# A hybrid S5 / sparse-attention trunk on one core: moving the state-space and indexer work to other places in the mixer's schedule

## Chip, cores, metric

One core of a Trainium2 chip runs the whole program. The metric is the device time in microseconds (us) of one execution; lower is better. Everything is float32. Engines: PE (TensorE, matmuls), ACT (ScalarE), DVE (VectorE), POOL (GpSimd), SP (SyncE, here the queue that loads weights).

## The reference

Two layers; x is 256 tokens by 1024. Each layer is FFN, mixer, FFN, each with a residual and a layer norm:

```
x = LN(alpha*x + 0.5*SwiGLU_1(x))          # D_FF = 2816
x = LN(alpha*x + HybridMixer(x))
x = LN(alpha*x + 0.5*SwiGLU_2(x))

HybridMixer(x):
  u, q, k, v, qi, ki, wi, g_ssm, g_attn = split(x @ w_in)
  # branch A: 32 groups of 16 channels, 64 complex states each
  states = associative_scan(a_bar, u @ b_bar)          # h_t = a*h_{t-1} + B u_t
  y = gelu(real(states @ c) + d*u);  y_ssm = y * sigmoid(y @ w_glu)
  # branch B: the indexer picks 64 of 256 keys for each query
  score = sum_h wi_h * relu(qi_h . ki) * scale;  sel = top_k(score, 64), block-causal
  y_attn = softmax(q k[sel] / 8 + rel_bias) v[sel]     # 8 heads of 64
  merged = sigmoid(g_ssm)*(y_ssm @ w_branch0) + sigmoid(g_attn)*(y_attn @ w_branch1)
  return merged @ w_out
```

## The kernel before

**Weights.** PE multiplies in fp32r, in three products that together keep float32 precision: each weight tile is loaded by SP into one of `RAW = 4` buffers `raw`, cast by ACT to its high part `whi` (`split_hi`, L400), and DVE subtracts to get the low part `wlo` (`split_lo`, L1130), in rings of `RING = 8` tiles. SP loads tile s only when tile s-4 was split by DVE (L312), and ACT casts it only when PE is through with tile s-8 (L399). A tile is 128 x 1024. `splits(s, n)` handles n tiles in a row, on ACT and on DVE each in its own order of work. PE's `split_mm` (L700 to L702) is one product of three matmuls, and one tile gives six of them per half of the tokens: a step.

**The mixer.** The input projection has nine column blocks `c` (`PROJ`: u, idx, q, k, v, gs, gs, ga, ga), two token halves `t`, and four tiles `q`. PE goes through them in order, and `hooks(l, c, t, q)` puts the small work of both branches behind the step with these numbers:

- `TURN_AT`: `proj_transpose`, the transposes of u, idx, q, k
- `PAIR_IN`: `ssm_in(half)`, input products of the state-space layer. ACT copies them to `gates` (`bu_copy`)
- `IDX_AT`: `idx_scores(n)`, three batches of index scores, in the same PSUM banks as `ssm_in`'s results. ACT applies ReLU and the weights (`relu_read`), DVE sums them (`idx_add`)
- `OUT_AT`: `ssm_out(q)`, the readouts of the four quarters of the states
- from block `ATT_C = 6` on, behind every second step (position j = 0, 2, ..., 18), `attention(r)`: scores of head r, the transpose of head r-1's probabilities, the values of head r-2.

In these texts s+n is the n-th tile from `mix(l, MIX0 + RING)` on, as in the code. Tiles s+12 to s+15 are block 5, s+16 to s+19 block 6, s+20 to s+23 block 7, s+24 and s+25 the GLU's weights, s+26 to s+29 block 8.

**The state-space layer** runs in four quarters. DVE rotates quarter q of the input into a real recurrence (`ssm_turn`, L1248 to L1251, four instructions with two SBUF inputs each) and scans it (`ssm_scan`, L1259, two instructions); POOL rotates the states back (`rotate_back`, six instructions, L1677 to L1682) and makes the decay of the quarter after next (`make_decay`, two more); PE reads them out with `ssm_out`. `ssm_turn` and `ssm_scan` are called rotation and scan below, with the quarter's number.

**Selection.** DVE's `select(l, i)` takes eight maxima of the scores and replaces them, eight times over, for each half of the queries, and writes a mask. The scores of head 0 wait for both masks.

All the rest of the order is written out by hand in the `mixer` function of each engine. An engine runs its instructions in order, so one that waits holds everything behind it.

Of the kernel before, what the change touches and what calls it, by code (L numbers as in the profile page):

```python
# [50 lines left out]
RING = 8  # L51
# [11 lines left out]
MIX0 = FFN_Q  # L63
# [7 lines left out]
PEEL = 3  # L71
LOOP_I = (NC_UP - PEEL) // 2

PAIR_IN = [(2, 0, 0), (2, 0, 3)]
TURN_AT = [(1, 1, 1), (2, 0, 1), (3, 1, 3), (4, 0, 2)]
IDX_AT = [(2, 1, 0), (2, 1, 2), (3, 0, 2)]
OUT_AT = [(5, 1, 1), (6, 0, 1), (6, 1, 3), (7, 1, 1)]
ATT_C = 6
LAST_K = 3

# [13 lines left out]
def build(nc, A, out):  # L94
# [115 lines left out]
    S = {}  # L210
# [22 lines left out]
    def used(s):  # L233

        return START + s
# [69 lines left out]
    with block:  # L305
# [87 lines left out]
        def _(act):  # L393
# [196 lines left out]
            def mixer(l):  # L590
                s = mix(l, MIX0 + RING)
                splits(s)
                proj_read(l, 0, 1)
                proj_read(l, 1, 0)
                splits(s + 4, 2)
                pt_read(l, 0)
                proj_read(l, 1, 1)
                splits(s + 6, 2)
                bu_copy(l, 0)
                pt_read(l, 1)  # L600
                bu_copy(l, 1)
                proj_read(l, 2, 0)
                relu_read(l, 0)
                splits(s + 8, 2)
                proj_read(l, 2, 1)
                relu_read(l, 1)
                splits(s + 10, 2)
                proj_read(l, 3, 0)
                relu_read(l, 2)
                splits(s + 12)  # L610
                proj_read(l, 3, 1)
                pt_read(l, 2)
                pt_read(l, 3)
                load_bias(l, 0)
                load_bias(l, 1)
                proj_read(l, 4, 0)
                splits(s + 16)
                proj_read(l, 4, 1)
                proj_read(l, 5, 0)
                splits(s + 20)  # L620
                proj_read(l, 5, 1)

                def gelu(g):
                    cols = slice(2 * g, 2 * g + 2)
                    act.wait_ge(S["y_sum"], 2 * l + g + 1)
                    nc.scalar.activation(u_t[:, cols, :], u_t[:, cols, :], ACT.Gelu_apprx_tanh
                                         ).then_inc(S["gelu_done"], 1)
                    act.wait_ge(S["gelu_done"], 2 * l + g + 1)
                    nc.scalar.copy(y_h[:, cols, :], u_t[:, cols, :]).then_inc(S["yh_done"], 1)

                for j in range(20):
                    r = j // 2
                    if j % 2 == 0:
                        if 1 <= r < N_HEADS + 1:
                            prt_read(l, r - 1)
                        if r < N_HEADS:
                            exp_probs(l, r)
                        if 2 <= r:
                            att_out(l, r - 2)
                    if 4 <= j < 8:  # L640
                        splits(s + 20 + j, 1)
                    if 12 <= j < 16:
                        splits(s + 16 + j, 1)
                    if j % 4 == 3:
                        proj_read(l, ATT_C + j // 8, j // 4 % 2)
                    if j == 15:
                        gelu(0)
                        gelu(1)
                for g in range(2):
                    if g == 0:  # L650
                        act.wait_ge(S["gm_done"], l + 1)
                    else:
                        act.wait_ge(S["pe_used"], used(mix(l, GLU0 + GLU_Q)))
                    nc.scalar.activation(glu[:, 2 * g:2 * g + 2, :],
                                         ps[:, 6 + g, :].rearrange("p (k n) -> p k n", k=2), ACT.Tanh,
                                         scale=0.5).then_inc(S["tanh_done"], 1)
                for g in range(2):
                    act.wait_ge(S["glu_ready"], 2 * l + g + 1)
                    nc.scalar.mul(ys_h[:, 2 * g:2 * g + 2, :], glu[:, 2 * g:2 * g + 2, :], 0.5
                                  ).then_inc(S["ysh_done"], 1)  # L660
                splits(mix(l, GLU0 + RING), GLU_Q)
                for t in range(NT):
                    ya_hi(l, t)
                splits(mix(l, LAST0 + RING))
                proj_read(l, NPROJ - 1, 1)
                splits(mix(l, BRS0 + RING), BRANCH_Q)

                def m_hi(t):
                    act.wait_ge(S["mt_done"], NT * l + t + 1)
                    src = xt_view(1) if t == 0 else ps[:, 0:2, :].rearrange("p b (k n) -> p (b k) n", n=P)  # L670
                    nc.scalar.mul(xh[:, :, tok(t)], src, 0.5).then_inc(S["mh_done"], 1)

                m_hi(0)
                splits(mix(l, BRA0 + RING), 3)
                m_hi(1)
                splits(mix(l, BRA0 + RING + 3), 1)
                transition(3 * l + 2, mix(l, FFN2_0))
# [435 lines left out]
        def _(dve):  # L1113
# [20 lines left out]
            def splits(s, n=4):  # L1134
                for q in range(n):
                    split_lo(0, s + q)
# [181 lines left out]
            def mixer(l):  # L1318
# [2 lines left out]
                splits(s + 4)  # L1321
                ssm_turn(l, 0)
                ssm_scan(l, 0)
                ssm_turn(l, 1)
                idx_add(l, 0)
                ssm_scan(l, 1)
                splits(s + 8, 2)
                idx_add(l, 1)
                splits(s + 10, 2)
                idx_add(l, 2)  # L1330
                splits(s + 12)
                select(l, 0)
                select(l, 1)
                splits(s + 16)
                ssm_turn(l, 2)

                def gate_merge(t):
                    if t == 0:
# [8 lines left out]
                for j in range(20):  # L1347
                    r = j // 2
                    if j % 2 == 0:
                        if r < N_HEADS:  # L1350
                            att_logits(l, r)
                        if 1 <= r < N_HEADS + 1:
                            invert(l, r - 1)
                    if j == 1:
                        ssm_scan(l, 2)
                        splits(s + 20, 1)
                    if j == 3:
                        splits(s + 21, 3)
                    if j == 5:
                        ssm_turn(l, 3)  # L1360
                    if j == 7:
                        ssm_scan(l, 3)
                        splits(s + 24, 1)
                    if j == 9:
                        splits(s + 25, 2)
                    if j == 11:
                        splits(s + 27, 1)
                    if j == 13:
                        splits(s + 28, 1)
                        dve.wait_ge(S["y_used"], NQ * (l + 1))  # L1370
                        dve.wait_ge(S["d_landed"], 16 * (l + 1))
                        for q in range(NQ):
                            u = u_t[:, q, :].rearrange("p (c e) -> p e c", e=2)
                            ins = nc.vector.scalar_tensor_tensor(out=u, in0=u, scalar=d_col[:, q:q + 1],
                                                                 in1=ps[:, YB:YB + 2, q * HALF:(q + 1) * HALF],
                                                                 op0=ALU.mult, op1=ALU.add)
                            if q % 2 == 1:
                                ins.then_inc(S["y_sum"], 1)
                    if j == 15:
                        splits(s + 29, 2)  # L1380
                    if j == 17:
                        for g in range(2):
                            dve.wait_ge(S["yh_done"], 2 * l + g + 1)
                            k = slice(2 * g, 2 * g + 2)
                            nc.vector.tensor_tensor(y_l[:, k, :], u_t[:, k, :], f32(y_h[:, k, :]), ALU.subtract
                                                    ).then_inc(S["y_split"], 1)
                        splits(s + 31, 1)
# [71 lines left out]
        def _(pool):  # L1459
# [224 lines left out]
            def states(l):  # L1684

                pool.wait_ge(S["tok_ready"], ready(3 * l + 1))
                zero = spare[:, 2:3].to_broadcast([P, 16]).rearrange("p (b v r) -> p b v r", b=2, v=2)
                op(h_st[:, :, :, :, 0], zero, zero, ALU.mult)
                make_decay(l, 0)
                make_decay(l, 1)  # L1690
                pool.wait_ge(S["split_done"], used(mix(l, MIX0 + RING + 16)))
                for q in range(NQ):
                    rotate_back(l, q)
                    if q + 2 < NQ:
                        make_decay(l, q + 2)
# [52 lines left out]
```

## Time and profile before

| | us |
|---|---|
| median of three runs (1172.55 to 1174.14) | 1173.84 |
| the profiled execution | 1174.14 |
| its span, first to last instruction | 1172.2 |
| PE busy in the span | 1147.5 (98%) |
| DVE / ACT / POOL busy | 763.9 / 556.7 / 405.8 |
| granted TensorE clock, mean | 0.993 of 2.4 GHz |

The first mixer takes the span from about 205 to 390 us, the second from about 785 to 965; both run the same instructions, with a fixed offset of 577.4 us (POOL's first rotation back starts at 260.72 and at 838.12). A row of a timeline gives the start, the time, and in brackets how long the engine sat idle before it and what ended that. Durations of matmuls are those of a pipeline: a matmul of 512 columns is shown with 0.39 us at full clock, but the next one begins 0.23 us later.

### The profile page before, as it was taken

How to read it: one execution, taken by the hardware profiler on the slowest of the kernel's cores; microseconds unless marked ns; L12 is line 12 of the kernel's file. 1: busy time of each engine (PE TensorE's matmuls, PEld its weight loads, DVE VectorE, ACT ScalarE, POOL GpSimd, SP SyncE). 2: the span in 40 equal slices, each digit the busy share in tenths (PEclk: the TensorE clock that was granted, in tenths of full speed). 3: DMA queues.
4: the chain of work that ended last, by engine and by line, in shares of the span. 5: the costliest groups of instructions: out<-in, count | busy, mean ns of one | idle time of the engine just before them, and what ended most of it. 6: DMA issues, size and time to landing. Idle time of an engine off the chain costs nothing.

```text
span 1172.2 us, 17704 instructions
## 1 busy us (share of the span) xinstructions
PE 1147.5 (98%) x5932; PEld 934.0 (80%) x5932; DVE 763.9 (65%) x1086; ACT 556.7 (47%) x795; POOL 405.8 (35%) x567
## 2 busy tenths in 40 slices
PE   8999999999999999999999999999999999999997
PEld 6888878877777788888788888887877778888885
DVE  5657746789747865675486555477896478645544
ACT  5545433574554454454245445336745535544430
POOL 2889885117600278997700000010374001000001
PEclk9999999999999999999999999999999999999999
DMA  8766653743526576666357575535454365757540
GB/s 261 229 210 196 216 175 106 224 131 112 174 73 216 177 207 204 186 218 211 117 175 231 169 245 187 191 93 187 157 165 127 121 204 164 226 185 232 189 152 36
DMA packets 158720, 207.50 MB, mean 177 GB/s; under 512 B 13145, under 2 KB 107673, under 8 KB 158657
## 3 DMA queue, kind: packets, MB, share of 16 engines
q1 hardware_dynamic: 154928, 201.70, 54.1%
q10 hardware_dynamic: 2704, 3.36, 1.0%
q0 software_dynamic: 1024, 1.61, 0.8%
q8 instruction: 37, 0.61, 0.2%
q14 instruction: 27, 0.21, 0.1%
HBM read 205.56 MB, written 1.06 MB: 176 GB/s over the span
## 4 chain that ended last, share of the span: by engine, by line
PE 82%; DVE 7%; ACT 4%; issue 3%; DMA 3%; SPq 0%; POOLq 0%; POOL 0%; DVEq 0%; ACTq 0%
PE ps L700 25%; PE ps L702 25%; PE ps L701 25%; DVE wlo L1130 4%; PE ps L727 2%; DMA raw<-in_w_in 1%; DVE score L1287 1%; PE ps L942 1%; ACT whi L400 1%; DMA raw<-in_ffn_w_up 1%; PE ps L717 1%; PE ps L894 1%; PE ps L963 1%; DMA raw<-in_w_branch 1%; PE ps L953 0%
## 5 line engine op out<-in xcount | busy, mean ns | idle before, releaser
L1130 DVE TENSOR_TENSOR wlo<-raw,whi 128x1024 fp32r<-128x1024 f32 (+1 forms) x372 | 484.1, 1319 | 193.3 <-ACT whi L400 179.8
L400 ACT CAST whi<-raw 128x1024 fp32r<-128x1024 f32 (+1 forms) x372 | 385.4, 1044 | 290.8 <-PE ps L702 231.0
L700 PE MATMUL ps<-whi,xh 128*128 128x512 f32 (+1 forms) x1056 | 420.9, 399 | 4.9 <-DVE wlo L1130 4.4
L702 PE MATMUL ps<-whi,xl 128*128 128x512 f32 (+1 forms) x1056 | 411.7, 390 | 0.0
L701 PE MATMUL ps<-wlo,xh 128*128 128x512 f32 (+1 forms) x1056 | 411.0, 389 | 0.0
L700 PEld LDWEIGHTS ps<-whi,xh 128*128 128x128 f32 x1056 | 199.8, 189 | 50.3 <-DVE wlo L1130 9.9
L702 PEld LDWEIGHTS ps<-whi,xl 128*128 128x128 f32 x1056 | 199.6, 189 | 41.9
L701 PEld LDWEIGHTS ps<-wlo,xh 128*128 128x128 f32 x1056 | 199.8, 189 | 37.5
L1492 POOL TENSOR_TENSOR rstd<-var_eps,cst 128x1 f32<-128x1 f32 x12 | 18.2, 1517 | 562.3 <-DVE var_eps L1177 562.3
L700 PE MATMUL ps<-whi,hh 128*128 128x512 f32 x352 | 141.3, 401 | 0.0
L702 PE MATMUL ps<-whi,hl 128*128 128x512 f32 x352 | 138.9, 395 | 0.0
L701 PE MATMUL ps<-wlo,hh 128*128 128x512 f32 x352 | 138.8, 394 | 0.0
L423 ACT ACTIVATE silu<-ps 128x256 f32<-128x256 f32 x88 | 33.2, 380 | 138.1 <-PE ps L702 137.5
L1158 DVE SCALAR_TENSOR_TENSOR h<-silu,ps 128x256 f32<-128x256 f32 x88 | 36.5, 417 | 94.8 <-ACT silu L423 94.8
L702 PEld LDWEIGHTS ps<-whi,hl 128*128 128x128 f32 x352 | 66.3, 188 | 15.6
L700 PEld LDWEIGHTS ps<-whi,hh 128*128 128x128 f32 x352 | 66.3, 188 | 14.6
L701 PEld LDWEIGHTS ps<-wlo,hh 128*128 128x128 f32 x352 | 66.4, 189 | 14.4
L1677 POOL TENSOR_TENSOR h_st<-tab_c,gates 128x512 f32<-128x512 f32 x8 | 13.9, 1731 | 117.0 <-DVE wlo L1130 90.9
L1468 POOL TENSOR_TENSOR small<-small 128x16 f32<-128x16 f32 x102 | 40.2, 394 | 7.9
L1172 DVE SCALAR_TENSOR_TENSOR x<-x,ps 128x512 f32<-128x512 f32 x24 | 16.5, 687 | 24.8 <-PE ps L702 24.6
L1468 POOL TENSOR_TENSOR b_bar<-tab_s,small 128x512 f32<-128x512 f32 (+5 forms) x32 | 32.6, 1018 | 0.0
L1148 DVE TENSOR_TENSOR hl<-ps,hh 128x512 f32 (+1 forms) x44 | 30.1, 683 | 0.1
(185 smaller groups left out, 1110.5 us busy)
## 6 DMA issues: line engine op xcount, KB each, us to landing
raw<-in_ffn_w_up SPq DMA_DIRECT2D x352, 256.0 KB, 4.0
raw<-in_ffn_w_down SPq DMA_DIRECT2D x176, 256.0 KB, 3.0
raw<-in_w_in SPq DMA_DIRECT2D x128, 256.0 KB, 3.4
raw<-in_w_branch SPq DMA_DIRECT2D x32, 256.0 KB, 3.0
raw<-in_w_out SPq DMA_DIRECT2D x32, 256.0 KB, 4.7
bias_g<-bias_rows ACTq DMA_DIRECT2D x16, 192.0 KB, 3.8
raw<-in_w_in SPq DMA_DIRECT2D x16, 148.0 KB, 2.3
affine<-in_ln_g SPq DMA_DIRECT2D x4, 512.0 KB, 5.2
```

Source lines behind the costliest of these rows:

```text
L400: nc.scalar.copy(whi[:, s % RING, 0:w], raw[:, s % RAW, 0:w]).then_inc(S["hi_done"], 1)
L423: nc.scalar.activation(silu[:, t, :], ps[:, 2 * b + t, 0:CW], ACT.Silu).then_inc(S["silu_done"], 1)
L700: nc.tensor.matmul(o, ah, bh, start=start, stop=False)
L701: nc.tensor.matmul(o, ah, bl, start=False, stop=False)
L702: return nc.tensor.matmul(o, al, bh, start=False, stop=stop)
L727: ins = nc.tensor.transpose(ps[:, 4 + b, k * SEQ + i * P:k * SEQ + (i + 1) * P], h[:, b, i, k * P:(k + 1) * P], ident[:, :])
L1130: nc.vector.tensor_tensor(wlo[:, s % RING, 0:w], raw[:, s % RAW, 0:w], f32(whi[:, s % RING, 0:w]), ALU.subtract).then_inc(S["split_done"], 1)
L1148: nc.vector.tensor_tensor(hl[:, k, :], ps[:, 4 + b, :].rearrange("p (k n) -> p k n", k=2), f32(hh[:, k, :]), ALU.subtract).then_inc(S["h_s ...
L1158: nc.vector.scalar_tensor_tensor(out=h[:, b, t, :], in0=silu[:, t, :], scalar=0.5, in1=ps[:, 2 * b + t, CW:2 * CW], op0=ALU.mult, op1=ALU. ...
L1172: link(nc.vector.scalar_tensor_tensor(out=x[:, i, cols], in0=x[:, i, cols], scalar=ALPHA, in1=ps[:, ACC[i] + j, :], op0=ALU.mult, op1=ALU. ...
L1468: ins = nc.gpsimd.tensor_tensor(o, a, b, f)
L1492: nc.gpsimd.tensor_tensor(rstd[:, i, :], var_eps[:, i, :], cst[:, 0:1], ALU.pow).then_inc(S["rstd_ready"], 1)
```

## The change

Positions on PE move, ACT's and DVE's orders move with them, and POOL waits for something else before its first rotation back. No instruction is added or taken out.

- PE: `ssm_in(1)` one step later; the three batches of index scores two steps later (the third from (3,0,2) to (3,1,0)); readout 0 from block 5's second half to its first, readout 2 from position j = 7 to 9, readout 3 from 13 to 15.
- ACT: `proj_read(l, 2, 0)` ahead of `bu_copy(l, 1)`; GELU behind the copies and scalings of position 16 instead of ahead of them.
- DVE: rotation 1 and scan 1 from behind scan 0 to a place between the splits s+13 and s+14; rotation 2 from ahead of the first head's logits to position 1; most of what follows two positions later.
- POOL: the first rotation back waits for the third batch of index sums (`idx_added`) and not for the split of tile s+15.

```diff
--- before.py
+++ after.py
@@ -71,10 +71,10 @@
 PEEL = 3
 LOOP_I = (NC_UP - PEEL) // 2
 
-PAIR_IN = [(2, 0, 0), (2, 0, 3)]
+PAIR_IN = [(2, 0, 0), (2, 1, 0)]
 TURN_AT = [(1, 1, 1), (2, 0, 1), (3, 1, 3), (4, 0, 2)]
-IDX_AT = [(2, 1, 0), (2, 1, 2), (3, 0, 2)]
-OUT_AT = [(5, 1, 1), (6, 0, 1), (6, 1, 3), (7, 1, 1)]
+IDX_AT = [(2, 1, 2), (3, 0, 0), (3, 1, 0)]
+OUT_AT = [(5, 0, 1), (6, 0, 1), (7, 0, 1), (7, 1, 3)]
 ATT_C = 6
 LAST_K = 3
 
@@ -598,8 +598,8 @@
                 splits(s + 6, 2)
                 bu_copy(l, 0)
                 pt_read(l, 1)
+                proj_read(l, 2, 0)
                 bu_copy(l, 1)
-                proj_read(l, 2, 0)
                 relu_read(l, 0)
                 splits(s + 8, 2)
                 proj_read(l, 2, 1)
@@ -643,7 +643,7 @@
                         splits(s + 16 + j, 1)
                     if j % 4 == 3:
                         proj_read(l, ATT_C + j // 8, j // 4 % 2)
-                    if j == 15:
+                    if j == 16:
                         gelu(0)
                         gelu(1)
                 for g in range(2):
@@ -1321,18 +1321,18 @@
                 splits(s + 4)
                 ssm_turn(l, 0)
                 ssm_scan(l, 0)
-                ssm_turn(l, 1)
                 idx_add(l, 0)
-                ssm_scan(l, 1)
                 splits(s + 8, 2)
                 idx_add(l, 1)
                 splits(s + 10, 2)
                 idx_add(l, 2)
-                splits(s + 12)
+                splits(s + 12, 2)
+                ssm_turn(l, 1)
+                ssm_scan(l, 1)
+                splits(s + 14, 2)
                 select(l, 0)
                 select(l, 1)
                 splits(s + 16)
-                ssm_turn(l, 2)
 
                 def gate_merge(t):
                     if t == 0:
@@ -1352,21 +1352,22 @@
                         if 1 <= r < N_HEADS + 1:
                             invert(l, r - 1)
                     if j == 1:
+                        ssm_turn(l, 2)
+                    if j == 3:
                         ssm_scan(l, 2)
                         splits(s + 20, 1)
-                    if j == 3:
+                    if j == 5:
                         splits(s + 21, 3)
-                    if j == 5:
+                    if j == 7:
                         ssm_turn(l, 3)
-                    if j == 7:
+                    if j == 9:
                         ssm_scan(l, 3)
                         splits(s + 24, 1)
-                    if j == 9:
-                        splits(s + 25, 2)
                     if j == 11:
-                        splits(s + 27, 1)
+                        splits(s + 25, 3)
                     if j == 13:
-                        splits(s + 28, 1)
+                        splits(s + 28, 2)
+                    if j == 15:
                         dve.wait_ge(S["y_used"], NQ * (l + 1))
                         dve.wait_ge(S["d_landed"], 16 * (l + 1))
                         for q in range(NQ):
@@ -1376,8 +1377,7 @@
                                                                  op0=ALU.mult, op1=ALU.add)
                             if q % 2 == 1:
                                 ins.then_inc(S["y_sum"], 1)
-                    if j == 15:
-                        splits(s + 29, 2)
+                        splits(s + 30, 1)
                     if j == 17:
                         for g in range(2):
                             dve.wait_ge(S["yh_done"], 2 * l + g + 1)
@@ -1688,7 +1688,7 @@
                 op(h_st[:, :, :, :, 0], zero, zero, ALU.mult)
                 make_decay(l, 0)
                 make_decay(l, 1)
-                pool.wait_ge(S["split_done"], used(mix(l, MIX0 + RING + 16)))
+                pool.wait_ge(S["idx_added"], len(IDX_BATCH) * (l + 1))
                 for q in range(NQ):
                     rotate_back(l, q)
                     if q + 2 < NQ:
```

## Rows read from the trace of the kernel before

**Rows 1.** Engine totals of the page: busy us, share of the span, instructions.
```profile
PE 1147.5 (98%) x5932; PEld 934.0 (80%) x5932; DVE 763.9 (65%) x1086; ACT 556.7 (47%) x795; POOL 405.8 (35%) x567
```

**Rows 2.** Timeline of PE, both mixers: start, us, what, idle before and releaser.
```profile
238.95 0.73 PE L929 MATMUL ps<-ki_t,qi_t 32*128 32x128 f32 x16 [0.55 <-ACT gates L532]
...
277.60 1.08 PE L912 MATMUL ps<-h_st,c_t 128*32 128x128 f32 x32
...
282.91 0.48 PE L942 MATMUL ps<-k_t,q_t 64*128 64x128 f32 x2
...
291.98 0.55 PE L953 MATMUL ps<-ident,prob 128*128 128x128 f32 x3 [1.97 <-ACT prob L563]
...
330.69 0.49 PE L953 MATMUL ps<-ident,prob 128*128 128x128 f32 x3
...
336.33 0.95 PE L963 MATMUL ps<-v_sb,prob_t 128*128 128x64 f32 x6 [1.71 <-ACT ya L581]
...
339.75 0.41 PE L700 MATMUL ps<-y_hl,whi 128*128 128x256 f32 x1
...
868.55 0.55 PE L953 MATMUL ps<-ident,prob 128*128 128x128 f32 x3 [1.14 <-ACT prob L563]
```

**Rows 3.** One stretch: length; busy of PE, PEld, DVE, ACT, POOL; clock; DMA.
```profile
284.00:298.00 14.00, 12.03 (x74) 8.38 (x74) 13.01 (x22) 6.82 (x14) 8.28 (x5) 0.88 0.53 159
```

**Rows 4.** Timeline of ACT, both mixers.
```profile
251.20 0.59 ACT L492 COPY stg<-ps 128x512 f32<-128x512 f32 x1 [1.03 <-PE ps L702]
...
288.09 1.05 ACT L400 CAST whi<-raw 128x1024 fp32r<-128x1024 f32 x1 [2.17 <-DMA raw<-in_w_in]
...
291.74 0.19 ACT L563 ACTIVATION_READ_ACCUMULATOR prob<-prob,neg_max 128x1 f32 x1
...
331.62 1.28 ACT L626 ACT_TABLE_LOAD   x1
...
335.66 0.52 ACT L581 ACTIVATE ya<-ps,inv_sum 128x64 f32<-128x64 f32 x2
...
864.65 1.05 ACT L400 CAST whi<-raw 128x1024 fp32r<-128x1024 f32 x1 [1.11 <-DMA raw<-in_w_in]
```

**Rows 5.** Timeline of DVE, both mixers.
```profile
230.92 1.23 DVE L1248 TENSOR_TENSOR h_st<-gates,tab_s 128x1024 f32<-128x1024 f32 x1
...
234.77 2.34 DVE L1259 TENSOR_TENSOR_SCAN gates<-decay,gates 128x512 f32<-128x512 f32 x2
...
243.35 0.69 DVE L1266 TENSOR_TENSOR relu<-relu 128x512 f32<-128x512 f32 x1 [2.54 <-ACT relu L545]
...
254.49 0.69 DVE L1266 TENSOR_TENSOR relu<-relu 128x512 f32<-128x512 f32 x1 [1.82 <-ACT relu L545]
...
256.02 4.62 DVE L1130 TENSOR_TENSOR wlo<-raw,whi 128x1024 fp32r<-128x1024 f32 x4
...
275.27 0.99 DVE L1288 TENSOR_SCALAR mask<-score 128x256 bf16<-128x256 f32 x1
276.18 6.46 DVE L1130 TENSOR_TENSOR wlo<-raw,whi 128x1024 fp32r<-128x1024 f32 x4
...
292.04 6.35 DVE L1130 TENSOR_TENSOR wlo<-raw,whi 128x1024 fp32r<-128x1024 f32 x3
...
335.42 0.69 DVE L1385 TENSOR_TENSOR y_hl<-u_t,y_hl 128x512 fp32r<-128x512 f32 x1 [0.49 <-ACT y_hl L629]
...
853.62 6.46 DVE L1130 TENSOR_TENSOR wlo<-raw,whi 128x1024 fp32r<-128x1024 f32 x4
...
879.07 1.56 DVE L1250 TENSOR_TENSOR gates<-gates,h_st 128x512 f32<-128x512 f32 x1
```

**Rows 6.** Timeline of POOL, first mixer.
```profile
260.72 1.29 POOL L1677 TENSOR_TENSOR h_st<-tab_c,gates 128x512 f32<-128x512 f32 x1 [45.27 <-DVE wlo L1130]
...
276.19 2.26 POOL L1468 TENSOR_TENSOR h_st<-h_st,h_tmp 128x512 f32<-128x512 f32 x1
278.40 2.02 POOL L1468 TENSOR_TENSOR decay<-small,cst 128x512 f32<-128x512 f32 x1
```

## The prediction, made before the result was known

> **What bounds the kernel now.** I read the page's engine totals first: PE is busy 98% of the span [rows 1], so time can only be won or lost in the few places where PE waits, or where its clock is low. The timeline of PE comes next; through the first mixer it shows three stops [rows 2]: 0.55 us ahead of the index scores at 238.95, 1.97 us ahead of the first probability transpose at 291.98, and 1.71 us ahead of the attention values at 336.33. The second mixer is the same program 577.4 us later, with 1.14 us at 868.55. After the 1.97 us stop the granted clock of the stretch is 0.88 [rows 3]: part of it ran at the lower of the two levels (1.2 GHz).
>
> Each stop is then followed back. At 291.98 PE waits for the exponential on ACT. ACT had been waiting for a weight tile: its last cast before the exponential began at 288.09, 2.17 us after ACT was free, because the DMA landed late [rows 4]. SP's queue could issue that load only when DVE had split the tile that held the same buffer, at 276.18 + 6.46 = 282.64 [rows 5]. So the chain is DVE splits s+16 to s+19, DMA, cast, gate copy, table load, exponential, PE: from the last split to the end of the exponential (291.74 + 0.19 = 291.93) it takes 9.3 us and has no slack at all. The first of these splits has some: it ends near 277.4, and PE starts the tile one step ahead of 282.91, at 281.5, which is 4.1 us of slack. (A step is six matmuls, 1.4 us: three of them and a restart lie between the readout at 277.60 and 282.91.) What sets the time of these splits is the order of DVE: they stand behind both top-k selections.
>
> **The change, first half of the mixer.** PE: the second input product and the index scores go one and two steps later. Index scores 0 reached PE at 238.4 (238.95 less its wait); now two more steps lie ahead of it, so it runs at 241.1, and the 0.55 us wait is gone, as the copy that it waited for comes first. DVE: the sum of index batch 0 started 4.4 us behind its scores (243.35 against 238.95) [rows 2, 5]; now 245.5. In the kernel before, rotation 1 filled most of this gap; now DVE idles in it from 237.1 to 245.5, 8.4 us, where it idled 2.5. ACT's string from batch 0 to batch 2 had one idle spot of 1.03 us [rows 4], so of the 2.1 us shift 1.0 is left at batch 2: it begins at 255.5 in place of 254.49 and ends at 257.0.
>
> Behind it the DVE order is now: 2 splits, rotation 1, scan 1, 2 splits, both selections, 4 splits. Before it was 4 splits, selections, 4 splits. Without interference the pieces are: splits 1.15 each (4.62 for four), rotation 3.85 (230.92 to 234.77), scan 2.3 [rows 5]. That is 257.0 + 2.3 + 3.85 + 2.3 + 2.3 = 267.7, where before it was 256.02 + 4.62 = 260.6: the selections start 7.1 us later.
>
> **The wait on POOL** changes as well. Rotating back waited for the split at the end of that row of four (260.64; POOL began at 260.72 [rows 6]) and so ran beside the selections, where its instructions took 1.3 us and DVE's were not slowed. Now it waits for index batch 2 and starts at 257.0, beside splits, rotation 1 and scan 1. The price of that is in the trace: four splits beside POOL's last instructions take 6.46 instead of 4.62 us, and POOL's take 2.26 and 2.02 instead of 1.3; three splits take 6.35, or 2.1 each against 1.15, so a DVE instruction waits 0.97 us for each POOL instruction that gets in between; in the rotation a half-size add takes 1.56 against 0.69 [rows 5, 6]. The two alternate, one by one. No row has a scan beside POOL. The Trainium skill (SBUF — State Buffer, § Who interferes with whom) has a rule for this: a DVE instruction with two SBUF inputs and a GpSimd instruction that reads SBUF shut each other out for the whole instruction; by it the scan is held as well and the term below is 7.8, and if the scan were free it would be 5.8. From 257.0 DVE has 10 instructions (2 splits, 4 of the rotation, 2 scans, 2 splits) and POOL has 6 + 2, then the next rotation's. (Behind POOL's wait are queued only its own rotations and decays; PE's readouts wait for them, the first at 271.3 at its new place, and rotation 0 ends at 269.) I count 8 full waits, 8 x 0.97 = 7.8 us, taking the scan like the rotation, the nearest rows: both read two SBUF tensors. If the scan is free it is 2 less, 5.8; with no interference at all it is 0.
>
> So the selections start at 267.7 + 7.8 = 275.5. They took 15.6 us (260.64 to 276.26); POOL is done before the second mask, which took 0.99 beside it, so I take 15.0: 290.5. First split at 291.6, fourth at 295.1 (no POOL beside them now). PE would want the first tile at 280.9: it stops there for some 10 us, part of it already one tile earlier: splits s+14 and s+15 come at 274 and 275.5, their DMA and cast let ACT do the copy that PE's next pass needs only near 280.5, some 4 us late. These earlier stops don't add, as DVE doesn't wait for PE there; the last decides.
>
> From the fourth split to its partner's cast it was 5.45 us in the first mixer (282.64 to 288.09) and 4.57 in the second (860.08 to 864.65) [rows 4, 5]. I take 4.6. From this cast to the end of the exponential 3.84. So 295.1 + 4.6 + 3.84 = 303.5, against 291.93: **+11.6 us**. PE itself, restarted at 291.6, needs four passes of work and some low clock, and comes at 301.5 at the latest, so it waits for the exponential again. In the second mixer the exponential was 0.8 earlier before (868.55 is 291.11 in the first one's time): **+12.4**. The low-clock stretch behind this stop is there before and after and cancels.
>
> **Second half.** Rotation 2 is now behind the first logits, not ahead. That makes the logits 3.85 us earlier against DVE, but the exponential hangs on the DMA, so this is worth 0. The splits that went later on DVE (s+20 to s+29) and the two readouts moved later (positions 9 and 15) have 1 to 3 us to spare when I lay the same durations behind 303.5: the tightest are the logits of head 7, behind the split s+29, with 1 us. Cover is a whole step of PE between logits and transpose; if it is gone, a stop of 1 to 2 us follows. The readouts are the same PE work at other places: 0.
>
> **GELU.** Before, ACT did the table load and four passes (331.62 on) ahead of the last copy of probabilities, and PE waited until 336.33, then ran at low clock up to the gate product at 339.75, 9.06 us behind the transpose at 330.69 [rows 2, 4]. Now the copy and one output scaling (0.5 us each) go first, table load at 1.7 us behind the transpose; up to the end of DVE's split of the result it takes 336.11 - 331.62 = 4.5 [rows 4, 5]. The gate product can start at 6.2; PE is there at 5.7. A 0.5 us wait remains. 9.06 - 6.2 = 2.9, and 0.2 of slow matmuls in the gate product: **-3.1 us**, per mixer.
>
> **The sum** is +11.6 + 12.4 - 2 x 3.1 = +17.8. The profiled execution took 1174.14, so 1191.9; it is 0.3 above the median of 1173.84, hence 1191.6. Differences under 0.2% (2.3 us) can't be told from none.
>
> **Rivals.** (a) The interference on DVE is smaller than counted. Scan free: 3.8 less over both mixers, 1187.8. None at all: 15.6 less, +2.2, so 1176.0. For it speaks only that no row shows the new pairing; against it each row where both engines run. (b) Faster: the selections' delay is taken up by slack, so that only the gains show. This decides at DVE's splits s+16 to s+19: were the last one at 278.8 or before, the exponential would meet PE, and both mixers would win the stop and its low clock (1.97 + 1.7, 1.14 + 1.7), the 0.55 and 3.1 of the GELU: -13.8, 1160. Against it: DVE's order puts 6.15 us of rotation and scan ahead of these splits and the chain behind them had no slack; even with no interference the last split comes at 287.3. It needs a mistake in my reading of the order. (c) No change: the loss in the first half is as large as the GELU's gain, 3.1 per mixer; that is (a) at its end with 1 us less, 1174. (d) More than counted: the logits come late again behind the splits moved to positions 5, 11 and 13, one stop of 1 to 2 us with low clock (1.7) per mixer, and the DMA takes the 5.45 of the first mixer: +4 to +8, 1196 to 1199.
>
> **Chances.** The forecast, 1186 to 1196, scan held or free: 0.66. (a) with most of the interference absent, 1177 to 1186: 0.12. (d): 0.10. (c): 0.05. (b): 0.07. Faster 0.07, same 0.05, slower 0.88. The range that leaves out no more than 2 in 10 takes the upper part of (a) and the lower part of (d): 1179 to 1197.
>
> **What would show it.** The DVE timeline: an idle spot of 8 us ahead of the sum of batch 0, splits and rotation 1 stretched (2.1 us where 1.15, scan 2.1 per pass where 1.15), the selections starting 15 us later. POOL's rotation near 2.1 us per instruction from 257. PE stopped by DVE's split ahead of the tile at 281, for 4 us or more, by an ACT copy one pass earlier, and by the exponential near 303. The 1.71 stop by the output scaling gone, a short one ahead of the gate product. I am wrong if the selections start before 268, if POOL and DVE don't stretch each other, or if PE's stop at that tile is absent.

## The result, and the profile after

| | before | changed |
|---|---|---|
| median of four runs, us | 1173.19 | 1192.98 |
| lowest to highest | 1171.86 to 1174.14 | 1191.81 to 1193.24 |
| profiled execution | 1174.14 | 1190.59 |

The changed kernel is slower: ratio 1.0168, 95% interval 1.015 to 1.0185, which is 17.6 to 21.7 us. Measured again beside the last experiments, the same pair gave 1.0203 (1.0185 to 1.022), with medians of 1193.12 for the changed kernel and 1169.92 for the one before; the kernel before was 2 to 3 us faster in the later runs, the changed one was not. Three single executions in the experiments (1263 and 2297 us of the kernel before, 1894 us of e6_pool_only) were slow ones, and the medians here leave them out.

First PE. The timeline of the changed kernel through both mixers: the stops that are new, what ended them, and the transposes to measure from. Left out are stops that both kernels have: ahead of the first input products (1.18 us at 227.72 in the kernel before, 0.65 at 227.83 in the changed one), and 0.2 to 0.8 us behind the attention. The stops in the second mixer's block 5 are the same as in the first within 0.02 us.

```profile
273.53 0.50 PE L700 MATMUL ps<-whi,xh 128*128 128x512 f32 x1 [0.81 <-DVE wlo L1130]
...
275.75 0.50 PE L700 MATMUL ps<-whi,xh 128*128 128x512 f32 x1 [0.55 <-DVE wlo L1130]
...
280.58 0.80 PE L700 MATMUL ps<-whi,xh 128*128 128x512 f32 x1 [3.17 <-ACT v_sb L503]
...
291.62 0.77 PE L700 MATMUL ps<-whi,xh 128*128 128x512 f32 x1 [3.90 <-DVE wlo L1130]
...
304.70 0.55 PE L953 MATMUL ps<-ident,prob 128*128 128x128 f32 x3 [0.41 <-ACT prob L563]
...
307.91 0.49 PE L942 MATMUL ps<-k_t,q_t 64*128 64x128 f32 x2
...
341.81 0.49 PE L953 MATMUL ps<-ident,prob 128*128 128x128 f32 x3
...
348.51 0.38 PE L700 MATMUL ps<-y_hl,whi 128*128 128x256 f32 x1 [0.72 <-DVE y_hl L1385]
...
876.28 0.77 PE L700 MATMUL ps<-whi,xh 128*128 128x512 f32 x1 [5.32 <-DVE wlo L1130]
...
888.78 0.55 PE L953 MATMUL ps<-ident,prob 128*128 128x128 f32 x3 [0.24 <-ACT prob L563]
...
932.90 0.39 PE L700 MATMUL ps<-y_hl,whi 128*128 128x256 f32 x1 [1.01 <-DVE y_hl L1385]
```

Against [rows 2]: the 0.55 us ahead of the index scores is gone. Three new stops lie in block 5 (0.81 and 0.55 for DVE's splits, 3.17 for the copy that ACT makes behind a late cast), one of 3.90 at the first tile of block 6 (5.32 in the second mixer), and the transpose of the first probabilities comes at 304.70 where it was 291.98. The 1.71 us ahead of the last attention values is gone, and 0.72 (1.01 in the second mixer) stands ahead of the gate product instead.

DVE says why. Its timeline, with the same columns:

```profile
234.95 2.34 DVE L1259 TENSOR_TENSOR_SCAN gates<-decay,gates 128x512 f32<-128x512 f32 x2
245.50 0.69 DVE L1266 TENSOR_TENSOR relu<-relu 128x512 f32<-128x512 f32 x1 [8.20 <-ACT relu L545]
...
257.08 3.46 DVE L1130 TENSOR_TENSOR wlo<-raw,whi 128x1024 fp32r<-128x1024 f32 x2
...
264.94 1.68 DVE L1250 TENSOR_TENSOR gates<-gates,h_st 128x512 f32<-128x512 f32 x1
...
268.35 4.01 DVE L1259 TENSOR_TENSOR_SCAN gates<-decay,gates 128x512 f32<-128x512 f32 x2
272.28 3.42 DVE L1130 TENSOR_TENSOR wlo<-raw,whi 128x1024 fp32r<-128x1024 f32 x2
...
290.04 0.29 DVE L1288 TENSOR_SCALAR mask<-score 128x256 bf16<-128x256 f32 x1
290.25 4.62 DVE L1130 TENSOR_TENSOR wlo<-raw,whi 128x1024 fp32r<-128x1024 f32 x4
...
874.91 4.63 DVE L1130 TENSOR_TENSOR wlo<-raw,whi 128x1024 fp32r<-128x1024 f32 x4
```

DVE idles 8.20 us ahead of the sum of index batch 0, where it idled 2.54 [rows 5]. From 257.08 on, DVE's instructions are stretched: two splits take 3.46 (4.62 for four before), a rotation's half-size add 1.68 for 0.69, the two scans 4.01 for 2.34. The selections begin at 272.28 + 3.42 = 275.70 and end at 290.33. The first split of block 6 ends near 291.5, and PE goes on at 291.62. Behind them the four splits run unhindered, 4.62. POOL in the same stretch:

```profile
257.24 2.22 POOL L1677 TENSOR_TENSOR h_st<-tab_c,gates 128x512 f32<-128x512 f32 x1 [41.16 <-DVE score L1275]
...
278.19 1.26 POOL L1680 TENSOR_TENSOR h_st<-tab_s,gates 128x512 f32<-128x512 f32 x1
```

Beside DVE's two-input instructions the first of POOL's takes 2.22 us; beside the selection one takes 1.26, where it was 1.29 before [rows 6].

ACT has the last link, from the casts of block 7 to the exponential, and the late logits of head 7:

```profile
294.68 1.04 ACT L400 CAST whi<-raw 128x1024 fp32r<-128x1024 f32 x1 [13.66 <-DMA raw<-in_w_in]
...
300.81 1.05 ACT L400 CAST whi<-raw 128x1024 fp32r<-128x1024 f32 x1 [0.82 <-DMA raw<-in_w_in]
301.76 0.59 ACT L510 ACTIVATE gates<-ps 128x512 f32<-128x512 f32 x1
...
304.46 0.19 ACT L563 ACTIVATION_READ_ACCUMULATOR prob<-prob,neg_max 128x1 f32 x1
...
339.39 0.40 ACT L563 ACTIVATE prob<-prob,neg_max 128x128 f32<-128x128 f32 x1 [1.79 <-DVE neg_max L1302]
...
343.96 1.28 ACT L626 ACT_TABLE_LOAD   x1
...
884.89 1.05 ACT L400 CAST whi<-raw 128x1024 fp32r<-128x1024 f32 x1 [0.26 <-DMA raw<-in_w_in]
```

And the granted clock of PE, by stretches (length, busy of PE, PEld, DVE, ACT, POOL, clock, DMA share and GB/s):

```profile
284.00:291.00 7.00, 3.72 (x17) 2.72 (x15) 6.45 (x33) 0.00 (x0) 0.00 (x0) 0.96 0.00 0
291.00:298.00 7.00, 6.38 (x15) 4.14 (x16) 4.89 (x11) 1.42 (x2) 0.00 (x0) 0.50 0.74 230
298.00:305.00 7.00, 6.59 (x53) 4.58 (x52) 3.86 (x9) 5.54 (x9) 0.00 (x0) 0.81 0.22 78
305.00:312.00 7.00, 7.00 (x38) 5.42 (x37) 6.09 (x15) 3.79 (x14) 4.42 (x3) 1.00 0.46 135
```

For the balance, PE's transposes of x mark the ends of the stages. Four of them in the kernel before, at the start and just behind the end of mixer 1 and of mixer 2:

```profile
212.86 1.04 PE L717 MATMUL ps<-ident,x 128*128 128x128 f32 x8
...
395.42 1.03 PE L717 MATMUL ps<-ident,x 128*128 128x128 f32 x8
...
789.90 1.03 PE L717 MATMUL ps<-ident,x 128*128 128x128 f32 x8
...
971.83 1.03 PE L717 MATMUL ps<-ident,x 128*128 128x128 f32 x8
```

and in the changed kernel:

```profile
213.49 1.04 PE L717 MATMUL ps<-ident,x 128*128 128x128 f32 x8
...
403.81 1.03 PE L717 MATMUL ps<-ident,x 128*128 128x128 f32 x8
...
797.82 1.03 PE L717 MATMUL ps<-ident,x 128*128 128x128 f32 x8
...
988.27 1.03 PE L717 MATMUL ps<-ident,x 128*128 128x128 f32 x8
```

The differences are 0.63, 8.39, 7.92 and 16.44. Mixer 1 lost 7.76, the FFNs between won 0.47, mixer 2 lost 8.52; with the 0.63 ahead of the first mixer (loads at the start) this is the difference of the two profiled executions, 16.45. Nothing outside the mixers counts. Within a mixer, at the first probability transpose the loss is 304.70 - 291.98 - 0.63 = 12.1 and 888.78 - 868.55 - 7.92 = 12.3, and the second half wins 4.3 and 3.8 back.

### The profile page after: what moved, and what is told of

It reads as the page before. It is cut to its first block, busy times and chain, and to the rows that moved or that the text cites. A ratio compares the mean times of both kernels' runs of the same rounds, so it can differ in the third digit from the quotient of the medians.

```text
span 1188.6 us, 17704 instructions
## 1 busy us (share of the span) xinstructions
PE 1152.4 (97%) x5932; PEld 935.1 (79%) x5932; DVE 772.9 (65%) x1086; ACT 556.6 (47%) x795; POOL 418.5 (35%) x567
## 4 chain that ended last, share of the span: by engine, by line
PE 76%; DVE 11%; ACT 5%; issue 4%; DMA 3%; SPq 0%; POOLq 0%; POOL 0%; DVEq 0%; ACTq 0%
PE ps L700 24%; PE ps L702 23%; PE ps L701 23%; DVE wlo L1130 5%; ACT whi L400 2%; PE ps L727 2%; DMA raw<-in_w_in 1%; DVE score L1287 1%; DVE gates L1259 1%; DMA raw<-in_ffn_w_up 1%; PE ps L717 1%; ACT relu L545 1%; PE ps L894 1%; DMA raw<-in_w_branch 1%; DVE gates L1249 1%
## 5 line engine op out<-in xcount | busy, mean ns | idle before, releaser
L1677 POOL TENSOR_TENSOR h_st<-tab_c,gates 128x512 f32<-128x512 f32 x8 | 17.5, 2185 | 141.3 <-DVE score L1275 82.6
```

Source lines behind the costliest of these rows:

```text
L1677: nc.gpsimd.tensor_tensor(h_re, co, g_re, ALU.mult)
```

## The experiments

Each is an edit of the kernel before or of the changed one. Medians in us; the ratio is to the kernel before in the same job, with its 95% interval.

| run | edit of | median | before | ratio |
|---|---|---|---|---|
| e1_gelu_back | changed | 1195.80 | 1170.75 | 1.0212 (1.0188 to 1.0237) |
| e2_gelu_only | before | 1166.22 | 1170.75 | 0.9970 (0.9953 to 0.9986) |
| e3_pool_waits_split | changed | 1181.83 | 1170.75 | 1.0097 (1.0073 to 1.0122) |
| e4_rotation1_early | changed | 1173.89 | 1170.75 | 1.0027 (1.0016 to 1.0038) |
| e5_both_back | changed | 1169.70 | 1170.29 | 1.0004 (0.9989 to 1.0019) |
| e6_pool_only | before | 1173.95 | 1170.29 | 1.0044 (1.0025 to 1.0063) |
| e7_casts_late | before | 1166.88 | 1170.29 | 0.9980 (0.9968 to 0.9992) |
| e8_gelu_and_casts | before | 1163.14 | 1170.29 | 0.9952 (0.9936 to 0.9969) |
| e9_readout2_later | before | 1164.76 | 1169.92 | 0.9955 (0.9941 to 0.9968) |
| e10_four_stops | before | 1162.33 | 1169.92 | 0.9935 (0.9920 to 0.9951) |
| e11_after_casts_late | changed | 1188.88 | 1169.92 | 1.0150 (1.0127 to 1.0173) |
| e12_after_again | changed, no edit | 1193.12 | 1169.92 | 1.0203 (1.0185 to 1.0220) |

Where an edit of the changed kernel is compared with it, I take 1193.1, its median both times that it ran (1192.98 and 1193.12). It did not run in the same jobs as e1 to e5, and the kernel before differed by up to 3.3 us from job to job (1169.92 to 1173.19), so a difference of less than that, as in e1, decides nothing by itself.

### POOL's wait: e3_pool_waits_split

```diff
-                pool.wait_ge(S["idx_added"], len(IDX_BATCH) * (l + 1))
+                pool.wait_ge(S["split_done"], used(mix(l, MIX0 + RING + 16)))
```

> The changed kernel, but POOL's first rotation back waits for the split of tile s+15 as in the kernel before, so that it runs beside the selections. Theory A (the interference of POOL and DVE costs 7.8 us of the selections' delay): selections start near 268 in place of 275.6, splits s+16 to s+19 end near 289.6 in place of 294.9, exponential near 298.5 in place of 304.7; readout 0 then waits some 4 us for its states, and the low clock behind the exponential is back (+1.7 per mixer): 8 to 9 us faster than the changed kernel in all, about 1184. Rival (interference is absorbed by PE's low clock and the DMA, the order of DVE alone makes the loss): within 2 us of the changed kernel.

11.3 us faster than the changed kernel. DVE and PE in the first mixer:

```profile
257.11 2.35 DVE L1130 TENSOR_TENSOR wlo<-raw,whi 128x1024 fp32r<-128x1024 f32 x2
...
263.22 2.34 DVE L1259 TENSOR_TENSOR_SCAN gates<-decay,gates 128x512 f32<-128x512 f32 x2
265.48 2.33 DVE L1130 TENSOR_TENSOR wlo<-raw,whi 128x1024 fp32r<-128x1024 f32 x2
...
283.27 6.46 DVE L1130 TENSOR_TENSOR wlo<-raw,whi 128x1024 fp32r<-128x1024 f32 x4
```

```profile
275.58 0.80 PE L907 MATMUL ps<-u_t,k_t 128*128 128x128 f32 x2 [4.09 <-POOL h_st L1468]
...
298.65 0.55 PE L953 MATMUL ps<-ident,prob 128*128 128x128 f32 x3 [3.37 <-ACT prob L563]
```

With DVE's order unchanged and POOL out of its way, two splits take 2.35 and two scans 2.34 again, and the selections start at 267.7 in place of 275.7: the waits cost 8.0 us on DVE, where the prediction had 7.8. The price is the 4.09 us stop of PE for POOL's states. It costs nothing in the end, as PE still waits 3.37 us for the exponential behind it. The exponential, still behind the casts, lets PE go on at 298.65 in place of 304.70. Theory A stands; its total of 8 to 9 us was 2 to 3 too small.

### DVE's order: e4_rotation1_early

```diff
+                ssm_turn(l, 1)
                 idx_add(l, 0)
+                ssm_scan(l, 1)
                 splits(s + 8, 2)
...
-                splits(s + 12, 2)
-                ssm_turn(l, 1)
-                ssm_scan(l, 1)
-                splits(s + 14, 2)
+                splits(s + 12)
                 select(l, 0)
```

> The changed kernel, but rotation 1 and scan 1 on DVE are where they were (around the sum of index batch 0, in the gap of 8 us); POOL still starts behind index batch 2. Theory A (order and interference both count): the 6.2 us of rotation and scan leave the chain and with them about half of the waits for POOL (3 or 4 of 8): selections start near 265, the last split near 285.5, exponential near 294: 9 to 10 us earlier per mixer, of which the low clock behind it takes 1.7 back: 15 to 17 us faster than the changed kernel, about 1177. Rival (only the interference counts, its rotations just meet other instructions): 2 to 4 us faster per mixer or less, 1185 to 1189.

19.2 us faster than the changed kernel, all but 3 us of the loss against the kernel before. DVE:

```profile
257.19 7.81 DVE L1130 TENSOR_TENSOR wlo<-raw,whi 128x1024 fp32r<-128x1024 f32 x4
...
279.53 4.62 DVE L1130 TENSOR_TENSOR wlo<-raw,whi 128x1024 fp32r<-128x1024 f32 x4
```

The four splits take 7.81 where they took 4.62: three waits for POOL. The selections start at 265.0, 10.7 earlier than in the changed kernel; 6.1 of that is the rotation and the scan themselves, the rest are waits for POOL that met them. The rival (2 to 4 us per mixer) is out.

### Both: e5_both_back

The two edits together.

> The changed kernel with both taken back: rotation 1 and scan 1 early on DVE, and POOL waiting for the split of tile s+15. What is left of the change is PE's places, rotation 2 behind the first logits, the late splits and GELU. Theory A (the two together are the whole loss): selections start near 261.6 (1.0 later than before, as the index batches are later), exponential 1 us later than in the kernel before, readout 0 at (5,0,1) finds its states ready; GELU's gain of 2.2 to 2.7 per mixer remains: 1 to 4 us faster than the kernel before. Rival (PE's new places or the late splits cost something of their own): slower than the kernel before by 2 us or more.

Equal to the kernel before within the error (1.0004). Of the loss nothing is left, but GELU's gain doesn't show either. PE's stops in the first mixer tell where part of it went:

```profile
262.09 1.12 PE L875 MATMUL ps<-ident,stg 128*128 128x128 f32 x8 [0.97 <-ACT q_t L523]
...
293.43 0.55 PE L953 MATMUL ps<-ident,prob 128*128 128x128 f32 x3 [2.67 <-ACT prob L563]
```

PE now waits 0.97 us (0.79 in the second mixer) for ACT's copy of q; the prediction took PE's new places as free. The copy stands behind four casts, and ACT waits 1.16 us for the tile of the third, because DVE splits s+10 and s+11 at 252.58, where the kernel before had them at 250.31. e4 has the same stop (0.92 and 0.80). The changed kernel and e3, with rotation 1 and scan 1 late, do not: their splits come at 251.6. So it takes both, the later index batches and scan 1 ahead of these splits. The stop at the exponential is 2.67 and 1.90 in place of 1.97 and 1.14. Against it, the 0.55 ahead of the index scores is gone. Laid beside e2 below (the kernel before with GELU alone moved), this kernel needs 1.4 and 1.1 us more per mixer from the first input products to the gate product, out of the 2 that GELU wins. The result is between the two expectations. The late splits and readouts and the later rotation 2 are still in this kernel and were not tried alone, so a part may be theirs.

### POOL's early start alone: e6_pool_only

```diff
-                pool.wait_ge(S["split_done"], used(mix(l, MIX0 + RING + 16)))
+                pool.wait_ge(S["idx_added"], len(IDX_BATCH) * (l + 1))
```

> The kernel before with one part of the change alone: POOL's first rotation back waits for index batch 2, no longer for the split. Theory A: splits s+12 to s+15 take about 7.8 in place of 4.6 us (as in the run with rotation 1 early), the selections start 3.2 later, but end without POOL beside the masks and the next splits (-2.5): exponential 0.5 to 1.5 us later, 1 to 3 us slower than before in all. So the interference is dear in the changed kernel only because rotation 1 and scan 1 stand there too. Rival (the early start of POOL costs its 8 waits wherever it is): 6 us or more per mixer, 12 or more slower.

3.7 us slower than before by the medians and 5.1 by the ratio (2.9 to 7.4), over the 1 to 3 of theory A and far from the 12 of the rival. The four splits take 7.83, as in e4, and the first selection starts 3.2 us later:

```profile
256.06 7.83 DVE L1130 TENSOR_TENSOR wlo<-raw,whi 128x1024 fp32r<-128x1024 f32 x4
```

The same new wait costs 11.3 us in the changed kernel and 4 to 5 here: 8 waits for POOL against 3 stand ahead of the selections, because rotation 1 and scan 1 stand there too.

### GELU: e2_gelu_only and e1_gelu_back

```diff
-                    if j == 15:
+                    if j == 16:
                         gelu(0)
                         gelu(1)
```

> The kernel before with GELU alone moved from position 15 to 16. Prediction's step: the 1.71 us stop and its low clock go, a stop of 0.5 us or less at the gate product remains, -3.1 us per mixer: 1167. Rival (GELU sets the gate product's start in any case and only shifts the stop): -1 per mixer or less, 1171 to 1173.

> The changed kernel with GELU back at position 15, ahead of the copy of the last probabilities. Theory A (the move alone is worth what the kernel before showed, 2 to 3 us per mixer): 4 to 6 us slower than the changed kernel, about 1198. Theory B (the last readout was moved to position 15, so that GELU's input comes only 0.4 us ahead of the copy anyway; the gate product then hangs on GELU in both orders): within 2 us of the changed kernel, 1191 to 1195, and the stop at the gate product stays near 1 us while one of 0.5 to 1 us appears ahead of the last attention values.

On the kernel before the move wins 4.5 us by the medians, 3.5 by the ratio: about 2 per mixer, not 3.1, and not under 1. Its trace shows no stop at the last values and 0.29 at the gate product:

```profile
331.41 0.49 PE L953 MATMUL ps<-ident,prob 128*128 128x128 f32 x3
...
337.67 0.39 PE L700 MATMUL ps<-y_hl,whi 128*128 128x256 f32 x1 [0.29 <-DVE y_hl L1385]
```

From the last transpose to the gate product this is 6.26 us (6.28 in the second mixer), as the prediction had it (6.2), against 9.06 and 8.80 in the kernel before. So the path is right, and in the traces it is worth 2.8 and 2.5; the medians show less.

Taken back from the changed kernel GELU costs 2.7 us by the medians and 1.1 by the ratios (1.0212 against 1.0203), between the two theories (4 to 6, or under 2) or in the second; the trace has the stop ahead of the last values back, of 1.43 and 2.67 us. This run doesn't decide how much of GELU's gain the late readout 3 takes.

### The last link: e7_casts_late, e8_gelu_and_casts, e11_after_casts_late

```diff
-                splits(s + 20)
+                splits(s + 20, 2)
                 proj_read(l, 5, 1)
...
                         if r < N_HEADS:
                             exp_probs(l, r)
...
+                    if j == 0:
+                        splits(s + 22, 2)
```

These are ACT's `splits`, the casts.

> The kernel before with ACT's casts of tiles s+22 and s+23 behind the first exponential instead of ahead of the gate copy. Theory A (the exponential hangs on these two casts, that is on the DMA behind DVE's splits, as the prediction says): the stops of 1.97 and 1.14 us and the low clock behind them go, 5 to 7 us faster than before. Rival (the exponential hangs on the logits behind rotation 2 on DVE, or the later casts make PE stop at block 7): 2 us faster or less.

> The kernel before with GELU at position 16 and the two casts behind the first exponential. If the two stops are independent, the gains add: 4.5 from GELU (measured) and 5 to 7 from the casts, 9 to 12 us faster than before. If they share something (a mixer that runs ahead just meets the next late thing): 6 or less.

> The changed kernel with the casts of s+22 and s+23 behind the first exponential, as in the run on the kernel before. Theory A (in the changed kernel the exponential, at 304.65, and PE, at 304.3 after a long stretch at the lower clock, come together, so the DMA of these tiles is no longer the only thing that sets the time): 0 to 2 us faster. Rival (the DMA and the casts set the time as they do before): the exponential comes 3 us earlier per mixer and the whole is 5 to 7 us faster.

On the kernel before, both stops at the exponential vanish and the whole is 3.4 us faster by the medians (2.3 by the ratio), less than the 5 to 7 expected and a little more than the rival's 2. Part of the rest is a new stop, for POOL's states of quarter 2:

```profile
302.78 0.49 PE L909 MATMUL ps<-u_t,k_t 128*128 128x128 f32 x2 [0.66 <-POOL h_st L1470]
```

With GELU the gain is 7.1 us by the medians (5.6 by the ratio), as the two measured gains add (3.4 + 4.5 = 7.9, or 2.3 + 3.5 = 5.8). It misses the expected 9 to 12 because the casts had been put in at 5 to 7. On the changed kernel the same edit is worth 4.2 us by the medians, 6.2 by the ratios (1.0150 against 1.0203) and 2.5 between the profiled executions, with four executions each: it doesn't decide between 0 to 2 and 5 to 7. Its trace says more. The exponential of head 0 ends at 301.0 (304.65 without the edit) and PE no longer stops for it, but PE comes to the transpose only at 304.10. So with the exponential out of the way the changed kernel still loses most of its time: it is set by the first split of block 6 and by the low clock behind it.

```profile
300.84 0.19 ACT L563 ACTIVATION_READ_ACCUMULATOR prob<-prob,neg_max 128x1 f32 x1
...
304.63 0.48 ACT L573 COPY prob_t<-ps 128x384 f32<-128x384 f32 x1 [1.72 <-PE ps L955]
```

### A better kernel: e9_readout2_later and e10_four_stops

e9 is e8 with `OUT_AT[2] = (7, 0, 1)`. e10 adds `PAIR_IN[0] = (2, 0, 1)` and `IDX_AT = [(2, 1, 1), (2, 1, 3), (3, 0, 2)]`.

> The kernel before with GELU at position 16, the two casts behind the first exponential, and readout 2 at (7,0,1) in place of (6,1,3), since the run with GELU and casts shows PE waiting 0.65 us per mixer there for POOL's states. Theory: that stop goes, GELU's input is not later (readout 3 stays): 1 to 1.5 us faster than with GELU and casts, 8 to 9 us faster than before. Rival: the stop was idle time taken out of a later one, no change against GELU and casts.

> The same as the run with readout 2 later, and two more small stops addressed: input product 0 one step later (it waited 1.2 to 1.5 us for ACT), index scores 0 and 1 one step later (0.55 us). Each moves DVE's first half later by about 1 us, where it idles 2.5 us, and the selections by up to 1 us. Theory: the stops are real PE time as long as the selections' delay is covered; the exponential has up to 2 us to spare since the casts were moved: 3 us faster than with readout 2 alone. Rival (the change's own mechanism: what moves the index batches later moves the selections and the splits of block 6 behind them): no gain or a loss of 1 to 2 us per mixer.

e9 didn't gain: it is 5.2 us faster than before, against 7.1 for e8, and by the ratios the two are the same (0.9955 and 0.9952). The stop for POOL went and one of 0.92 us came at the next probability transpose:

```profile
305.86 0.55 PE L955 MATMUL ps<-ident,prob 128*128 128x128 f32 x3 [0.92 <-ACT prob L563]
```

That is what the rival said. e10 is 2.4 us faster than e9, where 3 were expected, and at 1162.33 it has the lowest median, 0.65% below the kernel before; its interval overlaps that of e8, so against e8 the gain isn't shown. In its trace the stops ahead of the input products and of the index scores are gone, and the one at the exponential has grown to 1.37 us. It takes three of the changed kernel's ideas (GELU behind the copies, the index scores off their wait, readout 2 at position 9) and leaves rotation 1 and POOL where they were.

### The changed kernel again: e12_after_again

> The changed kernel, unedited, on the chip of these runs, as the base of the comparison for the runs that edit it: ratio to the kernel before between 1.015 and 1.0185, as measured; 1187 to 1193 us.

1193.12, as the first time (1192.98); the ratio is above the stated span because the kernel before ran faster this time. What differs in its trace are the lengths of the stops. In the first mixer it waits 5.29 us at block 6 (3.90 in the first profile) and 1.08 at the exponential (0.41), with the end at almost the same place (305.42). In the second mixer:

```profile
877.29 0.77 PE L700 MATMUL ps<-whi,xh 128*128 128x512 f32 x1 [3.70 <-DVE wlo L1130]
...
889.83 0.55 PE L953 MATMUL ps<-ident,prob 128*128 128x128 f32 x3 [2.52 <-ACT prob L563]
```

where the first profile had 5.32 and 0.24. From the first input products to this transpose both need 76.3 to 76.4 us. The stops and the stretches at the lower clock trade with each other from run to run; DVE's splits of block 6 and the exponential behind them set the sum.

## Why the prediction was right

The median moved by +19.8 against +17.8 forecast, inside the range, and the profiled pair by +16.45. The path that carries the loss was the right one; several terms on it were off, and that the total came this close is in part luck, as they partly cancel.

**The order of DVE and the waits for POOL: right, in place and size.** Selections at 275.7 (275.5 forecast), last split of block 6 at 294.9 (295.1). The scan, for which no row existed, is held by POOL as the rotation is: 4.01 for 2.34. The Trainium skill's rule (SBUF — State Buffer, § Who interferes with whom), that a DVE instruction with two SBUF inputs contends with a GpSimd instruction that reads SBUF, agrees with this 4.01. e3 isolates the waits (8.0 us on DVE, 11.3 us in all), e4 the order, e5 both.

**From the last split to the exponential: a term too small.** The sum had 4.6 us to the last cast; it took 300.81 - 294.87 = 5.9 in the first mixer and 884.89 - 879.54 = 5.35 in the second. The likely cause is that the splits, no longer spaced by POOL, set off the four loads closer together. In the first mixers of the other runs it was 6.84 (e4) and 6.17 (e6), where the four splits take 4.62, and 5.03 (e3) and 5.27 (e5), where they take 6.46. That fits, but I didn't isolate it.

**"PE comes at 301.5 at the latest": wrong.** PE came at 304.3. Behind the stop of 3.90 the granted clock was 0.50 for 7 us and 0.81 for 7 more; PE's matmuls are at the lower level from 291.62 to 299.50, which costs half of these 7.9 us, where the prediction prices such a stretch at 1.7. The exponential, at 304.65, hid it; e11 uncovers it.

**"The low-clock stretch behind this stop cancels": wrong.** PE waited only 0.41 us there and ran on at full clock: one head later (307.91) it had needed 3.2 us, where the kernel before needed 4.8. That gave 1.6 us per mixer back in this profile; in e12's second mixer PE waited 2.52 us there and the lower level came back.

**GELU, -3.1 per mixer: too large.** From the transpose to the gate product it took 6.70 and 6.98 us (6.2 forecast, 9.06 and 8.80 before), so 2.4 and 1.8 were won. ACT's table load began 2.15 us behind the transpose, not 1.7, because the exponential of head 7 had waited 1.79 us for logits behind DVE's splits: the place that the prediction named as tightest. On its own, where these logits are on time, the working holds (6.26 in e2's trace), and the whole gains about 2 per mixer.

**PE's places, taken as free: not by themselves.** In the changed kernel they cost nothing that can be seen, as the later stop covers it. In e5, where nothing does, GELU's 2 us per mixer are gone; the stop of 0.97 us for q belongs to these places together with the early scan 1, and the rest isn't assigned.

**The list of PE's stops: not complete.** The timeline of the kernel before has a further one, 1.18 us at 227.72 (1.52 in the second mixer), ahead of the first input products. It is in the changed kernel too (0.65 and 0.95; 1.42 and 1.17 in e12), so it carries nothing of the difference.

The errors partly cancel: in the profiled pair +0.5 and -0.1 at the transpose, -1.2 and -0.7 behind it against the forecast. The other 3.3 us of the median are not in the profiles: the changed kernel's other runs were 1.2 to 2.7 us above its profiled one, and the profiled one of the kernel before was 1.0 above its median.

## What to carry to other kernels

Before a wait of POOL is loosened, look what DVE does in that time. Beside the maxima and replacements of the selection POOL's instructions took 1.2 to 1.3 us and DVE's were not longer; beside a chain of two-input instructions each of POOL's adds about 1 us to the chain. An idle gap of an engine that works in order is worth something only for work that stands there; work taken out of it lands in front of what comes next, so follow the order to the first instruction on which PE waits. A stop of PE is to be counted with the lower clock behind it, and that stretch has no fixed length here, so leave a range for it.

## What the runs showed of the hardware that was not expected

Behind the stops of 0.81, 0.55, 3.17 and 3.90 us within 18 us PE ran at the lower level (granted clock 0.50) from 291.6 to 299.5, while it was busy 6.38 of 7 us. Behind the single stop of 1.97 us in the kernel before it was back after some 4 us. But the number of stops doesn't decide it: in the second mixer of e12 nearly the same series (0.81, 0.57, 3.19, 3.70) was followed by only 2.9 us at the lower level (from 877.3 to 880.2), where the first profile had 7.9 us behind 5.32 (876.3 to 884.2). In e12 another 3.6 us at the lower level lay ahead of the 3.70 stop, and 3.5 behind the next one, of 2.52. Behind the stops at the exponential, of 1.1 to 4.1 us in the kernel before and in e3, e4 and e5, the stretch was 3 to 5 us. So the same program gets its time at the lower level in different pieces from one execution to the next; what decides it the runs don't show.

One instruction with a single input did wait for POOL: the second mask took 0.99 us beside POOL [rows 5], and 0.29 in the changed kernel, where POOL had finished (290.04 above).
